# Routing and the first gather of a 64-expert layer regrouped by token halves, with the normalised rows' gain applied in the gathered columns

## The edit

Routing keeps the rows without gain and bias (cn_done in place of ln_done), and applies them as per-column scalars when columns are copied out of PSUM, and again when gathered columns are copied. Choosing runs for each half of 128 tokens, with the best groups found by max and match_replace in place of a rank. The first gather, and the rest of the shared product, stand ahead of the branch; the pick build, the low part of half 1, the gates and the maximum load move there too. The rows get gain and bias on VectorE in pair 30 (row_gain), from rows loaded after gate/up of pair 30. Slot gates come from two fp32r matmuls of four columns, summed by VectorE. In layer 0 VectorE copies four of the column blocks of half 1.

```diff
-            def dve(self, dve):
-                    gained = next_step(dve.tensor_tensor(h[:, a, :], h[:, a, :], self.gb[:, 0, :], ALU.mult))
-                    dve.tensor_tensor(h[:, a, :], h[:, a, :], self.gb[:, 1, :], ALU.add).then_inc(self.ln_done, 1)
...
+            def dve(self, dve):
+                self.norm(dve, 0)
+                self.norm(dve, 1)
+                if self.in_line:
+                    dve.wait_ge(self.xrh, 1)
+                    self.rows_low(dve, 0)
+                else:
+                    dve.wait_ge(self.tr_done, 4)
+                    for at in range(4, KC):
+                        dve.tensor_scalar(xT_now[:, at, P:2 * P], psum[:, 7, (at - 4) * P:(at - 3) * P], row_cols[:, 0, at:at + 1],
+                                          row_cols[:, 1, at:at + 1], ALU.mult, ALU.add).then_inc(self.xd_done, 1)
+                self.choose(dve, 0)
+                self.choose(dve, 1)
+                if not self.in_line:
+                    dve.wait_ge(self.xrh, 1)
+                    self.rows_low(dve, 0)
+                self.slots(dve)
...
+                def columns(a, q):
+                    i = 2 * a + q
+                    act.wait_ge(self.tr_done, i + 1)
+                    for k in range(4):
+                        at = 4 * q + k
+                        act.activation(xT_now[:, at, a * P:a * P + P], psum[:, 4 + i, k * P:k * P + P], ACT.Identity,
+                                       scale=row_cols[:, 0, at:at + 1], bias=row_cols[:, 1, at:at + 1]).then_inc(self.xf_done, 1)
...
                 turned(0)
                 scores(0)
-                shared(0, range(0, 4))
                 turned(1)
-                shared(0, range(4, 6))
+                self.shared(pe, 0, range(0, 2))
                 scores(1)
-                shared(0, range(6, KC))
-                shared(1, range(0, 6))
+                self.shared(pe, 0, range(2, 4))
                 pe.wait_ge(self.mk_done, 1)
...
+                self.shared(pe, 0, range(4, 6))
+                pe.wait_ge(self.mk_done, TC)
+                pe.matmul(second, before[:, 0, :], mk[:, 1, :], start=False, stop=True)
...
 # experts, SyncE
+                    sp.wait_ge(sh_gate_up, TC)
                     for u in range(2):
                         load_unit(sp, l, 5, 0, u)
+                    def load_rows():
+                        sp.wait_ge(gu_done, 2 * NP - 2)
+                        for i, name in enumerate(("ln_g", "ln_b")):
+                            sp.dma_start(rows[:, i, :], t[name][l, 0].partition_broadcast(P)).then_inc(rows_in, 16)
...
 # experts, VectorE
+                    def row_gain(a):
+                        dve.wait_ge(rows_in, 32)
+                        for i, op in enumerate((ALU.mult, ALU.add)):
+                            wait(dve, rows_step, 2 * a + i)
+                            dve.tensor_tensor(h[:, a, :], h[:, a, :], rows[:, i, :], op).then_inc(rows_step, 1)
...
                         def product(p):
+                            dve.wait_ge(sm["pt"], p.n + 1)
+                            for x in range(2):
+                                dve.tensor_reduce(gsl[half(x), p.b:p.b + 1], psum[half(x), 6, SEQ + 2 * x:SEQ + 2 * x + 2], AX.X, ALU.add)\
+                                   .then_inc(sm["gsl"], 1)
...
                         def stage(p):
                             if next_lower and p.fixed and p.c >= NP - 2:
                                 next_lower(dve, 0 if p.c == NP - 2 else 2)
+                            if p.c == NP - 2:
+                                for a in range(TC):
+                                    row_gain(a)
                             if p.before(NP - 1):
                                 product(p.ahead(1))
...
+                    build(0, 0)
+                    route.rows_low(dve, 1).then_inc(xl_ready, 1)
+                    x_out(0, 0, 1)
+                    route.most_chosen(dve, step, 0).then_inc(most_ready, 1)
+                    x_out(0, 0, 3)
+                    route.gates(dve, step, 1).then_inc(sm["gates"], 1)
+                    shared()
                     by_load(dve, sparse, dense)
...
 # experts, TensorE: slot gates of a pair
                             for a in range(TC):
-                                for x in range(2):
-                                    at = p.b * P + x * SLOTS
-                                    last = pe.matmul(psum[half(x), 6, SEQ:SEQ + 1], pick[:, p.qb, a, at:at + SLOTS].bitcast(F32),
-                                                     gq[:, p.qb, a, 2 * p.b + x:2 * p.b + x + 1], start=(a == 0), stop=(a == TC - 1))
+                                last = pe.matmul(psum[:, 6, SEQ:SEQ + 4], pick[:, p.qb, a, p.b * P:p.b * P + P],
+                                                 gate_parts[:, a, 2 * p.n:2 * p.n + 2, :].rearrange("p e s -> p (e s)"),
+                                                 start=(a == 0), stop=(a == TC - 1))
...
+                    route.shared(pe, 0, range(6, KC)).then_inc(sh_gate_up, 1)
+                    gather(0, 0, 0)
+                    gather(0, 0, 1)
+                    route.shared(pe, 1, range(0, 1))
+                    pe.wait_ge(sm["x_act"], 2)
+                    gather(0, 0, 2)
+                    route.shared(pe, 1, range(1, 2))
+                    pe.wait_ge(sm["x_dve"], 2)
+                    gather(0, 0, 3)
+                    route.shared(pe, 1, range(2, KC)).then_inc(sh_gate_up, 1)
                     by_load(pe, sparse, dense)
```

More of the change, by code:

```diff
@@ L455, in attention_b_parts @@
             flat = psum[:, :, :].rearrange("p b n -> p (b n)")
-            route = Routing(sem, l, Arena(f"r{l}", start=behind_ring))
+            route = Routing(sem, l, Arena(f"r{l}", start=behind_ring + ROUTE_AT), True)
+            routed.append(route)
             def load_bias(sp, j, b):
@@ L890, in build, with __init__ @@
         class Routing:
-            def __init__(self, sem, l, ar):
+            def __init__(self, sem, l, ar, in_line):
                 tag = f"r{l}_"
-                self.l = l
-                self.gb = ar("ln_gb", [P, 2, D_MODEL])
+                self.l, self.in_line = l, in_line
+                self.wr = ar("wr", [P, KC, N_EXPERTS])
+                self.eb = ar("eb", [P, N_EXPERTS])
+                self.sc, self.ch, self.mk, self.gt = (ar(n, [P, TC, N_EXPERTS]) for n in ("score", "choice", "chosen", "gate"))
+                self.before = ar("before", [P, 2, P])
                 self.stats = ar("stats", [P, TC, 2, 6])
@@ L898, in __init__ @@
                 self.rstd = ar("rstd", [P, TC])
[L899 to L903, removed]
                 self.most = ar("most", [1, 1])
                 self.m8 = ar("m8", [P, TC, N_GROUPS, 8])
[L906 to L910, removed]
+                self.gs, self.g8, self.gm, self.pen = (ar(n, [P, TC, N_GROUPS]) for n in ("gs", "g8", "gm", "pen"))
                 self.top8 = ar("top8", [P, TC, 8])
@@ new lines, in next_step, with link, norm @@
+            def next_step(self, ins):
+                self.steps += 1
+                ins.then_inc(self.step, 1)
+                return self.steps
+            def link(self, dve, ins):
+                self.links += 1
+                ins.then_inc(self.rc, 1)
+                dve.wait_ge(self.rc, self.links)
+            def norm(self, dve, a):
+                dve.wait_ge(self.y_ready, a + 1)
+                for n in range(2):
+                    sums = self.next_step(dve.scalar_tensor_tensor(
+                        out=h[:, a, n * 512:n * 512 + 512], in0=h[:, a, n * 512:n * 512 + 512], scalar=DN_ALPHA,
+                        in1=psum[:, 2 * a + n, :], op0=ALU.mult, op1=ALU.add))
+                for n in range(2):
+                    dve.wait_ge(self.step, sums - 1 + n)
+                    stats = self.next_step(dve.bn_stats(self.stats[:, a, n, :], h[:, a, n * 512:n * 512 + 512]))
+                dve.wait_ge(self.step, stats)
+                mean = self.next_step(dve.bn_aggr(self.mv[:, a, :], self.stats[:, a, :, :]))
+                dve.wait_ge(self.step, mean)
+                dve.tensor_scalar(self.rstd[:, a:a + 1], self.mv[:, a, 1:2], NORM_EPS, None, ALU.add).then_inc(self.eps_done, 1)
+                dve.wait_ge(self.sq_done, a + 1)
+                root = self.next_step(dve.reciprocal(self.rstd[:, a:a + 1], self.rstd[:, a:a + 1]))
+                dve.wait_ge(self.step, root)
+                dve.tensor_scalar(h[:, a, :], h[:, a, :], self.mv[:, a, 0:1], self.rstd[:, a:a + 1], ALU.subtract, ALU.mult)\
+                   .then_inc(self.cn_done, 1)
@@ new lines, in choose @@
+            def choose(self, dve, a):
+                sc, ch, mk = self.sc[:, a, :], self.ch[:, a, :], self.mk[:, a, :]
+                gs, g8, gm, pen = self.gs[:, a, :], self.g8[:, a, :], self.gm[:, a, :], self.pen[:, a, :]
+                dve.wait_ge(self.r_in, 96)
+                dve.wait_ge(self.re_done, a + 1)
```

(140 more changed lines are left out.)

232 lines of the change are left out of this document (80 added, 152 removed).

## What the kernel has to compute

```python
h = layer_norm(DN_ALPHA * h + mix, ln_g[layer, 0], ln_b[layer, 0])
ff = moe(h, ...)
h = layer_norm(DN_ALPHA * h + ff, ln_g[layer, 1], ln_b[layer, 1])

def moe(h, ...):                       # 64 experts, 8 groups, top 8 from 4 groups
    scores = sigmoid(tok @ w_router)
    choice = scores + e_bias
    grp_score = top_k(choice by group, 2).sum(-1)
    choice = where(group among the best 4, choice, -inf)
    eidx = top_k(choice, 8)
    gate = scores[eidx] / sum * ROUTED_SCALE
    return grouped_experts(tok, eidx, gate, ...) + swiglu(tok, ws_gate, ws_up, ws_down)
```

## The kernel as it stood

| what | us |
|---|---|
| median of three runs | 1585.97 |
| the profiled execution, its own time | 1587.38 |
| its span | 1585.7 |
| TensorE busy | 1507.2 (95%) |
| VectorE busy | 517.9 (33%) |
| ScalarE busy | 449.0 (28%) |
| data moved | 494.16 MB, mean 312 GB/s |
| mean granted TensorE clock | 0.975 |
| first gate/up matmul of the experts, layer 0 / layer 1 | at 245.3 / 1081.44 |
| VectorE idle before the last pair's product, layer 1 | 9.45 |

### Its profile

How to read it: one execution, slowest core, us unless ns; L and a number is a source line. 1 busy time by engine, 2 the same in 40 slices (tenths; PEclk the granted TensorE clock), 3 DMA queues, 4 the chain that set the end, 5 groups by cost and what they waited for, 6 DMA issues and landing times. The chain is left out here.

```text
span 1585.7 us, 21102 instructions
## 1 busy us (share of the span) xinstructions
PE 1507.2 (95%) x8724; PEld 935.1 (59%) x8724; DVE 517.9 (33%) x873; ACT 449.0 (28%) x881; POOL 16.0 (1%) x21
## 2 busy tenths in 40 slices
PE   8888969999999999997999999999999999999995
PEld 6776845454454554544899999864554544545542
DVE  2655461111121121114645565562121211211214
ACT  3344322112121121115454455431121121211211
POOL 0110000000000000000000000000000000000000
PEclk9998979999999999998999999999999999999998
DMA  6355385999999999995577765376999999999980
GB/s 231 93 197 196 106 356 219 404 416 422 419 418 417 421 420 418 415 403 148 217 209 165 184 183 126 136 314 253 392 421 421 420 416 420 417 417 419 421 367 27
DMA packets 85904, 494.16 MB, mean 312 GB/s; under 512 B 9292, under 2 KB 26252, under 8 KB 31277
## 3 DMA queue, kind: packets, MB, share of 16 engines
q1 hardware_dynamic: 85804, 492.75, 80.3%
HBM read 491.57 MB, written 1.15 MB: 311 GB/s over the span
## 5 line engine op out<-in xcount | busy, mean ns | idle before, releaser
L1499 PE MATMUL psum<-ring,m_X 128*64 128x512 f32 x2048 | 452.2, 594 | 0.0
L1499 PEld LDWEIGHTS psum<-ring,m_X 128*64 128x64 f32 x2048 | 141.7, 137 | 255.8 <-issue 255.8
L1519 PE MATMUL psum<-ring,m_s_s_hid 128*64 128x512 f32 x1024 | 230.7, 592 | 1.0 <-issue 1.0
L1389 DVE SCALAR_TENSOR_TENSOR m_s_s_act<-m_s_s_sig,m_s_slot_gate,psum 128x256 f32<-128x256 f32 x64 | 30.8, 481 | 465.0 <-ACT m_s_s_sig L1312 465.0
L1519 PEld LDWEIGHTS psum<-ring,m_s_s_hid 128*64 128x64 f32 x1024 | 73.8, 137 | 146.1 <-issue 146.1
L1399 DVE TENSOR_TENSOR m_s_y_lo<-psum,m_s_y_hi 128x512 fp32r<-128x512 f32 x128 | 88.6, 692 | 159.8 <-ACT m_s_y_hi L1331 159.8
L1312 ACT ACTIVATE m_s_s_sig<-psum 128x256 f32<-128x256 f32 x64 | 24.5, 383 | 393.6 <-PE psum L1499 393.6
L1331 ACT ACTIVATE m_s_y_hi<-psum 128x512 fp32r<-128x512 f32 x128 | 76.5, 597 | 156.9 <-PE psum L1519 156.9
L1470 PE MATMUL psum<-m_s_pick,xh 128*128 128x256 f32 x512 | 103.9, 284 | 6.9 <-DVE m_s_pick L1379 6.9
L1527 PE MATMUL psum<-m_s_y_hi,m_s_pickT 128*128 128x512 f32 x256 | 108.3, 423 | 1.7 <-DVE m_s_y_lo L1399 1.7
L1470 PE MATMUL psum<-m_s_pick,xl 128*128 128x256 f32 x512 | 103.6, 284 | 0.0
(11 more groups left out here) (248 smaller groups left out, 1695.9 us busy)
## 6 DMA issues: line engine op xcount, KB each, us to landing
ring<-in_moe_w_gate SPq DMA_DIRECT2D x128, 1024.0 KB, 12.3
ring<-in_moe_w_up SPq DMA_DIRECT2D x128, 1024.0 KB, 14.3
ring<-in_moe_w_down SPq DMA_DIRECT2D x128, 1024.0 KB, 8.6
raw<-in_b_w_in_parts SPq DMA_DIRECT2D x24, 1536.0 KB, 7.7
raw<-in_a_w_q SPq DMA_DIRECT2D x8, 1024.0 KB, 5.1
a_wo<-in_a_w_o SPq DMA_DIRECT2D x8, 1024.0 KB, 7.5
b_bias<-bias_lines SPq DMA_DIRECT2D x16, 384.0 KB, 9.6
b_wo<-in_b_w_o SPq DMA_DIRECT2D x4, 1024.0 KB, 12.7
```

The costliest lines, as they stand in the source:

```text
L1389: dve.scalar_tensor_tensor(out=av[:, :], in0=sig[:, :], scalar=gsl[:, p.b:p.b + 1], in1=psum[:, 4 + p.b, D_EXPERT:], op0=ALU.mult, op1=ALU ...
L1499: last = pe.matmul(psum[half(x), 4 + p.b, :].rearrange("p (i f) -> p i f", i=2), X[:, p.qb, k, 2 * p.b + x, :], ring[:, at:at + 2, k * D_E ...
L1519: last = pe.matmul(psum[half(x), 6 + m, :], hid[:, j, half(x)], down_weights(p.slot, x, j, m), start=(j == 0), stop=(j == 1))
```

## Measured

The kernel needs nearly the same time, 0.31% less.

The changed kernel took 1582.51 us (median of 7 runs, 1579.25 to 1583.39), the kernel before 1587.0 us beside it (1583.79 to 1588.64). The ratio is 0.9969, 95% interval 0.9959 to 0.998: 4.5 us faster by the medians.

A forecast was written before the change was run, and what follows sets the result against it. TensorE was taken to bound the kernel around the change, with the DMA full but transfers early. Sum: 1586.0 - 4 - 4.5 (routing) - 6.5 (pairs) + 5 (row passes) = 1576 us, between 1569 and 1582.

The forecast's parts named there:

- the four row passes in layer 0: End of layer 0's experts: passes on VectorE hold the last slot gate and product, 5 us more; layer 1 nothing.
- Routing, 4 us less in layer 1 and 4.5 us less in layer 0: Before the experts: earlier scores and pick start the first gate/up matmul 4 us sooner in layer 1, 4.5 in layer 0.
- the branch behind the shared product: End of routing: the branch, behind the second shared product, costs TensorE a gap of its own, 1 to 2 us.
- Pairs, 6.5 us less: Expert pairs: two fp32r gate products take about 0.15 us instead of 412.89 to 413.14; 6.5 us less over 64 pairs.
- The forecast's way to a loss: Whole kernel: routing gain eaten, narrow products save nothing, row passes stall both layers; about 1593 us, chance of slower 0.04.

## Afterwards

### Why the prediction missed

The direction was right, but the fall was 4.5 us where 10 us had been forecast (1576 us, range 1569 to 1582; measured 1582.51). The step that failed is the price of the four row passes in layer 0: 5 us in the sum, 8.5 us measured, because the slow clock behind the wait was left out. Beside it stands a loss of 3.0 us in a stretch that the sum had at nothing. The main cause of the measured outcome: the regrouped routing saves 11.8 us and the pairs 4.3 us, and 8.5 us of it are given back at the end of layer 0's experts, where four passes over the rows (5.06 us of VectorE) stand ahead of the last slot gate. TensorE waits 4.90 us for that gate and then runs its next products at little over half clock. Another 3.0 us go in the attention of layer 1. With the row passes left out in layer 0 the kernel took 1574.61 us, 7.9 us less.

- **Routing, 4 us less in layer 1 and 4.5 us less in layer 0: too small.** Measured 5.7 and 6.1 us. VectorE's part was read rightly: layer 1's pick, the 0/1 matrix that selects the experts' rows, was forecast 12 us earlier and came 12.7 us earlier (22.4 us behind the layer norm, where it had been 35.1 us). But the forecast charged TensorE 1 to 2 us for the branch behind the shared product, a term that stood on no row; the trace shows none (a weight load at 1078.20 behind one at 1077.77, the usual spacing). With the choice of half 0 held until both halves had scores, the first gate/up products came 3.9 and 3.6 us later and the kernel took 1590.07 us. So the vector engine's chain sets when TensorE can begin, and behind it TensorE worked from 1066.89 to the first gate/up product at 1079.06 with one wait of 0.38 us.
- **Pairs, 6.5 us less: too large by a third.** A pair fell from 15.07 to 15.00 us, 4.3 us over both layers. With the slot gates alone put back to eight float32 instructions the pair took 15.11 us and the kernel 1590.75 us, so the narrow products were worth 0.11 us a pair; the forecast had 0.10 us, but for a reason that does not hold, so the size is luck. It had them hold TensorE for 0.15 us in place of 0.25 us. In the traces that interval grew, from 0.25 to 0.30 us; what shrank is the time from the start of the transposes ahead of them to their own, from 0.31 to 0.13 us. Another 0.04 us a pair were lost elsewhere. Rows of a pair place it in the gathers and combining products: two rounds of gather with one of combining took 2.80 us before (409.54 to 412.34) and 2.86 us after (402.51 to 405.37). Why was not tested.
- **Row passes, 5 us more in layer 0 and nothing in layer 1: right place, wrong size.** This is the step that failed. Layer 1 paid nothing (19.81 us from the last gate/up to the closing norm, 19.71 before). Layer 0 paid 8.5 us: 4.90 us of waiting, 3.0 us because the down products behind it ran at a granted clock of 0.55 on average (6.5 us) where they had run at 1.00 (3.5 us), and 0.6 us around them. The price of a stall is its wait and the slow clock behind it. The Trainium skill ("TensorE: Matmul & The Clock Gate", What's actually happening) says that the throttled state, 1.2 GHz, is the default, and that activity releases it; this trace agrees, with a granted clock of 0.55 behind the wait and 1.00 again from 723.3 on.
- That the passes held the gate by their place in the queue was right: with the slot gate and product moved ahead of them the down products started on time, layer 0 won 4.1 us and layer 1 lost 4.0 us, at 1583.32 us in all. The slot-gate reduction at 716.23 starts where the passes end, though ScalarE's copy that it waits for began at 704.91 and took 0.38 us. The Trainium skill ("Perfetto Trace Analysis", Tensor Engine Instruction) calls VectorE's queue strictly first in, first out; the trace agrees.
- **Which result the down products needed was read too widely.** The forecast named the last slot gate and the product. Before the change the down products began at 720.19, ahead of that product (720.85); with the passes left out in layer 0 they began at 714.23, behind the slot gate (713.68) and again ahead of the product (714.81). So of the two they wait for the slot gate alone. VectorE's passes came ahead of it because the same change had moved its writing from ScalarE (713.76 before) to VectorE. Leaving it on ScalarE was not tried; with slot gate and product ahead of the passes the combining products waited 3.04 us for VectorE instead.
- **Not foreseen:** the attention stretch of layer 1, whose own code did not change, took 3.0 us more by the means of two traces each, and 1.2 us more at the least over all traces. By the first product with the projection weights 0.9 us of it are lost, and a wait for ScalarE took 1.83 us in one changed trace and 0.7 us in the other. The change moved part of the weight loads for this stretch behind the row loads; whether that is the cause stays open.
- The forecast's way to a loss (the shared product and the branch eat the routing's gain, the narrow products save nothing, both layers stall: 1593 us) did not come about.

The sum by measured terms is -5.7 - 6.1 - 4.3 + 8.5 + 3.0 = -4.6 us, against -4 - 4.5 - 6.5 + 5 = -10 us. Two gains were forecast too small by 3.3 us together and one too large by 2.2 us, the stall was 3.5 us short, and 3.0 us were missing. The errors partly cancel; had the routing gained only what was forecast, this sum would leave 1.3 us.

### What to carry to other kernels

Where work is moved off a start-up path onto an engine that looks idle on average, read that engine's queue at the place where the work lands: a few microseconds ahead of the one small result that the busy engine waits for cost nearly all of their length. Look also at which engine writes that small result before and after the change. Price such a stall as the wait plus the slow clock behind it (4.9 + 3.0 us here). And a chain that needs both halves of the tokens is worth cutting in two even when the total work of its engine grows: VectorE did 36 us more in all, and the experts started 6 us earlier in each layer.

### What the runs showed of the hardware

- The branch behind the shared product cost TensorE no visible time, its operand having been stored 6.9 us earlier (1071.33 to 1078.20): the weight loads around it are 0.43 us apart, like those before.
- TensorE's granted clock was low behind both kinds of wait: 0.55 in the 6.5 us of products behind a wait of 4.90 us, 0.63 in the 3.1 us behind a wait of 3.04 us, when the slot gate and product were put ahead of the row passes.
- Two fp32r products of four columns with 128 columns of weights took 0.11 us a pair less than eight float32 instructions of one column with 64. The gain is in the hand-over: the first start 0.13 us behind the transposes' start (405.61 to 405.74), the others 0.31 us (409.25 to 409.56). From there to the next product it is 0.30 and 0.26 us.
- Copying columns with scale and bias in halves costs more than one plain copy: VectorE took 539 ns for 128x256 out of PSUM, ScalarE 559 ns, so 1.0 us of either engine's busy time (two copies overlap a little) for what one copy of 128x512 did in 692 and 597 ns. No wait of TensorE for these copies shows in the pairs.
